# Gate and up weight slabs cut by expert instead of by row half

**Profiler page.** The page is one execution under the profiler, slowest core; times in us unless marked ns, Lnnn a source line. Parts: engine busy times, 40 slices in busy tenths (PEclk is TensorE's granted clock), DMA queues, the critical chain, the costliest instruction groups (busy, mean ns, idle before and its releaser), DMA issues.

```text
span 742.5 us, 8554 instructions
## 1 busy us (share of the span) xinstructions
PE 694.8 (94%) x3412; PEld 391.6 (53%) x3412; DVE 227.6 (31%) x404; ACT 144.2 (19%) x209; POOL 11.7 (2%) x14
## 2 busy tenths in 40 slices
PE   6999999999999899999999999998998999899892
PEld 4887889887776635435435434432442542443341
DVE  2644434444555501501501501410230150140024
ACT  3564333334444000100100100100000110010005
POOL 0000000000000000000000000000000000000005
PEclk9999999999999999999999999999999999999997
DMA  8899841055966399999999999999999999999962
GB/s 300 284 360 299 295 169 57 1 174 176 397 215 209 135 324 414 418 409 377 410 418 366 416 415 409 406 410 420 395 419 411 416 414 414 402 415 418 410 276 114
DMA packets 78469, 244.80 MB, mean 330 GB/s; under 512 B 7280, under 2 KB 11248, under 8 KB 78320
## 3 DMA queue, kind: packets, MB, share of 16 engines
q1 hardware_dynamic: 77776, 244.26, 85.7%
q10 hardware_dynamic: 672, 0.26, 0.2%
HBM read 242.40 MB, written 2.10 MB: 329 GB/s over the span
## 4 chain that ended last, share of the span: by engine, by line
SPq 49%; PE 40%; DMA 3%; issue 3%; DVE 2%; ACT 1%; POOL 1%; POOLq 0%; DVEq 0%; ACTq 0%
SPq L328 49%; PE bank L382 8%; PE bank L384 8%; PE bank L383 8%; PE bank L544 5%; DMA slot<-in_g_final 2%; PE bank L558 2%; PE bank L522 2%; DMA slot<-in_w_in 1%; PE bank L432 1%; PE bank L442 1%; PE bank L414 1%; PE bank L451 1%; PE bank L422 1%; PE bank L463 0%
## 5 line engine op out<-in xcount | busy, mean ns | idle before, releaser
L544 PE MATMUL bank<-slot,picked 128*64 128x512 f32 x1024 | 228.1, 596 | 16.0 <-DMA slot<-in_w_up 10.2
L544 PEld LDWEIGHTS bank<-slot,picked 128*64 128x64 f32 x1024 | 71.0, 137 | 166.1 <-issue 137.2
L558 PE MATMUL bank<-slot,act_cols 128*64 128x512 f32 x512 | 115.2, 597 | 0.0
L832 DVE TENSOR_TENSOR w_lo<-slot,w_hi 128x1024 fp32r<-128x1024 f32 x64 | 78.4, 1226 | 106.2 <-ACT w_hi L654 106.2
L382 PE MATMUL bank<-w_hi,tr_hi 128*128 128x512 f32 x256 | 102.6, 401 | 2.7 <-DVE tr_lo L825 2.5
L383 PE MATMUL bank<-w_lo,tr_hi 128*128 128x512 f32 x256 | 100.6, 393 | 0.0
L384 PE MATMUL bank<-w_hi,tr_lo 128*128 128x512 f32 x256 | 100.6, 393 | 0.0
L654 ACT CAST w_hi<-slot 128x1024 fp32r<-128x1024 f32 x64 | 67.0, 1048 | 100.7 <-PE bank L384 94.5
L1057 DVE SCALAR_TENSOR_TENSOR act_rows<-bank,slot_scale,silu 128x512 f32<-128x512 f32 x8 | 6.0, 751 | 236.5 <-ACT silu L744 236.5
L522 PEld LDWEIGHTS bank<-pick,u 128*128 128x128 f32 x576 | 67.3, 194 | 18.3 <-issue 13.5
L522 PE MATMUL bank<-pick,u 128*128 128x128 f32 x576 | 71.8, 282 | 2.8 <-DVE picked L1010 2.8
(11 more groups left out here) (129 smaller groups left out, 298.7 us busy)
## 6 DMA issues: line engine op xcount, KB each, us to landing
slot<-in_w_gate SPq DMA_DIRECT2D x64, 1024.0 KB, 18.2
slot<-in_w_up SPq DMA_DIRECT2D x64, 1024.0 KB, 18.2
slot<-in_w_down SPq DMA_DIRECT2D x64, 1024.0 KB, 18.7
slot<-in_w_out SPq DMA_DIRECT2D x16, 1024.0 KB, 5.0
slot<-in_w_in SPq DMA_DIRECT2D x15, 1024.0 KB, 11.2
xs<-in_x SPq DMA_DIRECT2D x4, 512.0 KB, 9.8
out_y<-slot SPq DMA_DIRECT2D x4, 512.0 KB, 3.9
slot<-in_w_in SPq DMA_DIRECT2D x2, 512.0 KB, 8.3
```

Of the source, the lines that this page charges most:

```text
L544: last = nc.tensor.matmul(bank[which][e * CAP:(e + 1) * CAP, :], picked[i][:, kk, e * CAP:(e + 1) * CAP], slot[s][:, at:at + BLK], start=k ...
L558: last = nc.tensor.matmul(bank[2 + 2 * half + n][e * CAP:(e + 1) * CAP, :], act_cols[:, c, e * CAP:(e + 1) * CAP], slot[s][:, at:at + BLK] ...
L832: nc.vector.tensor_tensor(w_lo[:, h], slot[j % MIX_SLOTS][:, h * HALF:(h + 1) * HALF], w_hi[:, h].bitcast(f32), ALU.subtract).then_inc(lo_ ...
```

**Starting point.**

| what | value |
|---|---|
| median of 3 runs (lowest to highest) | 743.53 us (741.43 to 744.51) |
| the profiled execution, its time / its span | 744.68 us / 742.5 us |
| granted TensorE clock, mean | 0.989 of full speed |
| PE busy, whole span | 694.8 us (94%) |
| gate and up matmuls (L544), busy / idle before them | 228.1 us / 16.0 us, of it 10.2 for slabs of w_up |
| down matmuls (L558), busy / idle before them | 115.2 us / 0.0 us |
| DMA, whole span | 244.80 MB in 78469 packets, mean 330 GB/s |
| gate, up and down slabs | 64 issues each, 1024 KB, 18.2 to 18.7 us from issue to landing |
| chain of waits that ended last | SyncE's queue (the slab loads) 49%, PE 40%, DMA 3% |

**Task.**

```python
a = jnp.einsum('nd,edf->nef', hf, w_gate)      # w_gate, w_up: (16, 2048, 512)
v = jnp.einsum('nd,edf->nef', hf, w_up)
act = jax.nn.silu(a) * v * combine[:, :, None]
out = jnp.einsum('nef,efd->nd', act, w_down)   # w_down: (16, 512, 2048)
```

**Patch.** Gate and up slabs hold four rows of one expert in each partition (one run of 8 KB in memory) where they held two rows of both (two runs of 4 KB). TensorE now waits for two slabs ahead of the eight products (k, e) of a quarter, and frees both at the last k. Down slabs are as before.

```diff
-        gate_v = w_gate.rearrange("(q e) (g p h k) n -> q g h p e (k n)", e=2, p=P, h=2, k=KPB // 2)
+        gate_v = w_gate.rearrange("(q e) (g p k) n -> q g e p (k n)", e=2, p=P, k=KPB)
...
                     if k < 4 * NB:
                         src = (gate_v, up_v)[k % 4 // 2][bass.ds(pairs + i, 1), k // 4, k % 2]
+                        dst = slot[s][:]
...
-                    sp.dma_start(slot[s][:].rearrange("p (e m) -> p e m", e=2),
-                                 src.rearrange("q p e m -> p (q e) m")).then_inc(slot_full[s], 16)
+                    if k < 4 * NB:
+                        src = src.rearrange("q p m -> p (q m)")
+                    sp.dma_start(dst, src).then_inc(slot_full[s], 16)
...
+                slabs = [slot_of(first + 4 * g + 2 * which + e) for e in range(2)]
+                for e in range(2):
+                    slab_in(first + 4 * g + 2 * which + e, turn)
                 for k in range(KPB):
-                    s = slot_of(first + 4 * g + 2 * which + k // 2)
-                    if k % 2 == 0:
-                        slab_in(first + 4 * g + 2 * which + k // 2, turn)
                     kk = g * KPB + k
                     for e in range(2):
-                        at = (e * 2 + k % 2) * BLK
                         last = nc.tensor.matmul(bank[which][e * CAP:(e + 1) * CAP, :],
                                                 picked[i][:, kk, e * CAP:(e + 1) * CAP],
-                                                slot[s][:, at:at + BLK], start=kk == 0, stop=kk == KK - 1)
-                    if k % 2:
-                        last.then_inc(slot_free[s], 1)
+                                                slot[slabs[e]][:, k * BLK:(k + 1) * BLK], start=kk == 0, stop=kk == KK - 1)
+                        if k == KPB - 1:
+                            last.then_inc(slot_free[slabs[e]], 1)
```

More of the change, by code:

```diff
@@ L216, in build @@
         w_out_v = w_out.rearrange("(g k p) (b n) -> b g p k n", p=P, k=KPB, b=NB)
-        gate_v = w_gate.rearrange("(q e) (g p h k) n -> q g h p e (k n)", e=2, p=P, h=2, k=KPB // 2)
-        up_v = w_up.rearrange("(q e) (g p h k) n -> q g h p e (k n)", e=2, p=P, h=2, k=KPB // 2)
+        gate_v = w_gate.rearrange("(q e) (g p k) n -> q g e p (k n)", e=2, p=P, k=KPB)
+        up_v = w_up.rearrange("(q e) (g p k) n -> q g e p (k n)", e=2, p=P, k=KPB)
         down_v = w_down.rearrange("(q e) (c p) (n m) -> q n c p e m", e=2, p=P, n=2)
@@ L318, in load_turn @@
                         src = (gate_v, up_v)[k % 4 // 2][bass.ds(pairs + i, 1), k // 4, k % 2]
+                        dst = slot[s][:]
                     else:
-                        src = down_v[bass.ds(pairs + i, 1), (k - 4 * NB) // FC, k % FC]
+                        src = down_v[bass.ds(pairs + i, 1), (k - 4 * NB) // FC, k % FC].rearrange("q p e m -> p (q e) m")
+                        dst = slot[s][:].rearrange("p (e m) -> p e m", e=2)
                     if first and j < SLOTS:
```

**Outcome.** New time over old: 0.9912, so faster.

The changed kernel takes 737.65 us (median of 8 runs, 735.96 to 739.96) where the kernel before takes 743.79 us (8 runs). The ratio is 0.9912, with a 95% interval of 0.9896 to 0.9928: 0.9% faster. Its profiled execution took 738.03 us, its span is 735.9 us, 6.6 us shorter than the span of before, at the same granted clock (0.989).

A forecast was written before the change was run, and what follows sets the result against it. The prediction took the kernel, where the change acts, as bound by its weight stream: 743.5 us less 8.8 for larger packets plus 1.8 for the coarser grain gives 736.5 us, range 729 to 745.

The forecast's parts named there:

- the weight stream sets the pace until the last down slab: Expert stage: DMA engines busy without a gap at 408 GB/s, so any stream time saved lies on the path.
- a packet has about 10 ns fixed: DMA engines: 84.7 ns per 2 KB packet, 159.5 per 4 KB, so 309 ns per 8 KB, or 424 GB/s.
- all of it, 8.8 us, shortens the kernel: The 112 gate and up slabs not loaded ahead: 277 us at 424 GB/s for 286 at 411, all on the path.
- the coarser grain: At the queue's restart: the first slot comes free one slab's matmuls later, about 1.8 us, carried to the end.
- the tail stays as it is: End of the kernel: down slabs and tail unchanged, with no term in the sum.
- The sum: Whole kernel: 743.5 - 8.8 + 1.8 = 736.5 us.
- The feared other side: Memory limits the rate: no gain, waits in twos cost 1.8 us at the start and more each turn; near 747 us; slower 0.10.

**Why the prediction held, and where its terms were off.**

The forecast was 736.5 us, as 743.5 - 8.8 + 1.8; measured were 737.65 us. Main cause: each gate and up packet carries 8 KB where it carried 4 KB, and the DMA engines, which set the pace, need 309 ns for one of 8 KB and twice 159 ns for two of 4 KB (medians of the traces). With the same slabs, order and waits but runs of 4 KB the kernel took 744.03 us against 743.93 us of the kernel before, so nothing was left of the gain; with runs of 2 KB it took 758.52 us.

- **That the weight stream sets the pace until the last down slab.** Right as far as the last gate and up slab. The DMA engines are busy all through the expert stage in both kernels, and their rate rose from 408 to 418 GB/s with no more busy time. TensorE took it up. But it waited for no down slab in either kernel: behind the last slab of w_up the changed kernel is paced by TensorE's own work.
- **That a packet has about 10 ns fixed.** Right, and so were the times of a packet worked out from it, 84.7, 159.5 and 309 ns for 2, 4 and 8 KB: the median packets took 86, 159 and 309 ns. From 300 to 690 us the changed kernel moved 163.0 MB, the same slabs in runs of 4 KB 159.2 MB, and 3.8 MB are 9 us of stream.
- **That all of it, 8.8 us, shortens the kernel.** This term was too large. The last slab that TensorE waits for came only 7.2 us earlier than with runs of 4 KB (692.59 against 699.80 us), and the kernel's time fell by 6.8 us, which is 7.6 ns for each of the 896 packets saved on each engine (about 2 ns either way). With at most seven slabs under way the same bytes were moved by 690 us (163.1 MB) and that slab came 8.5 us earlier (691.25 us). So it fits that the rest lies in bytes of later slabs that are in flight together with the awaited one, but it rests on one trace of each kernel and isn't shown otherwise.
- **That the coarser grain (waits and releases for two slabs at once) costs 1.8 us, at the restart of the queue, and is carried to the end.** The size was right and the place wrong. With the old slabs and the coarse grain alone the restart was 1.7 us later, but the last awaited slab was not (699.22 against 699.32 us). The price came at the other end: behind that slab TensorE has 16 matmuls to do and not 8, 3.65 us against 1.94. That the two come to nearly the same is luck.
- **That the tail stays as it is.** Wrong by 1.6 us. Before, the last step hung on the load of g_final, which waited in the queue behind the last down slabs and landed at 722.2 us. It left slack of some 1.6 us on TensorE's side: from the start of the last down products to the end of the span it was 34.7 us, and 33.1 us after the change. This fits that the coarse grain alone took 744.79 us, not told apart from the kernel before (ratio 1.0015, 0.9995 to 1.0035). In the changed kernel g_final lands 6.7 us earlier and TensorE sets the end.
- **The sum.** Where the forecast had -8.8, +1.8 and nothing for the tail, the two traces have -6.7, +1.7 and -1.6. The two misses, 2.1 us too much from the stream and 1.6 us left out at the tail, nearly cancel, so that the total is within 1.2 us is in part luck.
- **The feared other side,** that the rate is a limit of the memory, the gain nil and the waits in twos a further loss, ending near 747 us, did not come about: the slices with 8 KB packets mostly read 420 to 428 GB/s, where before the change the stream averaged 408, and the waits in twos alone took 744.79 us.

The Trainium skill, page "DMA: Bandwidth & Descriptors", section "Why small descriptors are slow (HBM only)", states a fixed overhead for each packet inside the DMA engine on trn2. The runs agree in kind: 7.6 ns a packet in the kernel's time. The section goes on to call joining descriptors "only worth it at ≤256 B desc size". That is said of joining several descriptors into one packet and not of longer runs, and no run here tests it; longer runs, 8 KB in place of 4 KB, brought 0.9%. The same page, section "Where 436 GB/s comes from", puts the ceiling at 435 GB/s; the fastest slices of 10 us of the changed kernel read 428.

**What to carry to other kernels.**

Where the DMA engines are busy without a gap, count packets as well as bytes: multiply the packets saved on each engine by the fixed time of a packet, which two run lengths in one's own trace give roughly (here 10 ns, of which the kernel's time showed 7.6). Then follow the gain to the last transfer that is waited for, and look at what else stood in the same queue behind it. A coarser grain left more work behind the last arrival here, 3.65 us in place of 1.94, though it delayed no arrival.

**What had not been expected.**

- How many slabs are under way goes with the packets of each. From issue to landing an up slab took 13.8 us in 2 KB packets, 18.2 in 4 KB and 24.2 in 8 KB, though the rate hardly differs. In the kernel before, SyncE was held about 2.3 us at most issues. The chain of waits shows this as "SyncE's queue, 49%" before, "PE 61%" after, and, with the cap of seven, "DMA 54%"; the DMA engines are busy without a gap in all three, so these shares don't tell which resource is short.
- The stream dips in every kernel at about the same places: 361 to 388 GB/s near 330 to 350 us and 390 to 410 us before, 384 to 410 after. In the changed kernel these stretches carry mostly down slabs, still in 4 KB packets. What makes the dips stays open.
